# Reordering the first half of an eight-core layer: loads, key turning and row maxima

## What was changed

It touches `project` and the part of the score maxima that block 0 uses; the attention and the output code keep their order. Loads are queued in another order, the rows of `x_fold` among the `x_t` tiles. Keys and queries are multiplied by cosine and sine and rotated as they come from the projection, and the head's rstd is multiplied in last, by the operation that also writes both doubled halves, in place of ScalarE's doubling copy. The squares of the keys are taken on VectorE; the additions of epsilon go from GpSimd to VectorE and ScalarE. The folds of units 0 and 1 stand ahead of the first evacuation. The context unit is handled fourth, not third. A gate or Fourier projection can be queued in four parts, and the maxima of block 0 are taken unit by unit, each waiting for its own unit of keys and query part, between such parts. Gate rows are accumulated among these maxima. The same queues are rewritten on all engines; the diff is cut to its core.

```diff
+KEY_ORDER = (0, 1, 2, FT, 3)
+PARTS = 4
...
+MAX_FIRST = [(qt, kc) for e, kcs in ((0, (0, 1, 2, 4)), (1, (0, 1, 2, 4))) for kc in kcs for qt in (e, e + 2)] + [(qt, 3) for qt in (0, 2, 1, 3)]
...
         def load_rows(at):
+            if at == 1:
+                sp.wait_ge(s.m, 2)
+            elif at >= ROW_SLOTS:
+                sp.wait_ge(s.acc, 4 * (at - ROW_SLOTS) + 2)
             sp.dma_start(k.xf[at % ROW_SLOTS][:], d["x_fold"][ROW_ORDER[at]]).then_inc(s.xf[at % ROW_SLOTS], 16)
 
-        def load_rope(first, last, loaded):
-            sp.dma_start(k.rope[:, first:last], d["rope"][:, first:last]).then_inc(loaded, 16)
-
-        def load_mod(j, part):
+        def load_rope():
+            sp.dma_start(k.rope[:], d["rope"]).then_inc(s.rope, 16)
+
...
+        load_mod(0)
+        load_mod(1)
+        load_mod(2)
+        load_xt(0)
+        load_small()
+        load_mod(3)
+        load_xt(1)
+        load_key_weights()
+        load_xt(2)
+        load_xt(3)
+        load_rows(0)
         load_xt(4)
         load_xt(5)
-        sp.wait_ge(s.mod_row, 1)
-        for j in range(4, 8):
-            load_mod(j, 0)
         load_xt(6)
+        load_rows(1)
         load_xt(7)
-        load_rows(0)
+        load_mod(4)
+        load_mod(5)
         load_xt(8)
         load_xt(9)
-        load_rope(0, ROPE_SPLIT, s.rope)
-        sp.wait_ge(s.m, 2)
-        load_rows(1)
+        load_mod(6)
+        load_mod(7)
         load_xt(10)
         load_xt(11)
+        load_rope()
         load_rows(2)
-        for i in range(12, KT):
-            load_xt(i)
-        load_rope(ROPE_SPLIT, KT, s.rope_late)
-        sp.dma_start(k.w_q[:], d["w_query"]).then_inc(s.w_q, 16)
-        sp.wait_ge(s.acc, 2)
+        load_xt(12)
+        load_xt(13)
         load_rows(3)
-        sp.wait_ge(s.x_tr, KD // 2)
+        load_xt(14)
+        load_xt(15)
+        load_rows(4)
+        load_xt(16)
+        load_xt(17)
         load_gate(0)
+        load_query_weights()
         load_gate(1)
-        sp.wait_ge(s.acc, 6)
-        load_rows(4)
-        sp.dma_start(k.coef[:], d["coef"]).then_inc(s.coef, 16)
-        sp.wait_ge(s.kv, NG)
+        load_fourier()
         load_gate(2)
-        sp.wait_ge(s.q_proj, OT)
         load_gate(3)
+        load_coef()
         load_gate(4)
-        sp.wait_ge(s.acc, 10)
-        sp.dma_start(k.w_f[:], d["w_fourier"]).then_inc(s.w_f, 16)
-        for n in range(5, GATES):
-            load_gate(n)
-        sp.wait_ge(s.gate_zero, 1)
-        sp.wait_ge(s.k_tr, UNITS)
-        sp.dma_start(k.gate_acc[0:1, :], d["b_mod"][0:1, 2 * D:3 * D]).then_inc(s.gate_bias, 16)
-        for c in range(KD):
-            load_mod_gate(c)
+        load_gate(5)
+        load_gate_bias()
...
-            pool.wait_ge(s.square, 4 * at + 4)
-            nc.gpsimd.tensor_scalar(k.stat_eps[:, t, :], k.stat[:, t, :], 1.0 / D, EPS, ALU.mult, ALU.add).then_inc(s.eps, 1)
...
         token_rstd(0)
-        pool.wait_ge(s.gains, 1)
-        pool.wait_ge(s.rope, 16)
+        token_rstd(1)
+        set_ones()
         rope_gain(0, ROPE_SPLIT, 1)
-        key_unit(0)
-        token_rstd(1)
-        key_unit(1)
-        token_rstd(FT)
-        pool.wait_ge(s.rope_late, 16)
         rope_gain(ROPE_SPLIT, SEQ // P, 1)
         rope_gain(SEQ // P, KT, 0)
+        key_unit(0)
+        token_rstd(FT)
+        key_unit(1)
+        token_rstd(2)
+        key_unit(2)
+        weight_low(0)
         key_unit(FT)
-        pool.wait_ge(s.v, CTX_UNIT + 1)
-        nc.gpsimd.memset(k.keys[HD:HD + 1, :, 1, :].bitcast(F32), 1.0).then_inc(s.ones, 1)
-        pool.wait_ge(s.ones, 1)
-        token_rstd(2)
-        query_rstd(0)
-        weight_low(0)
-        key_unit(2)
         token_rstd(3)
         weight_low(1)
+        key_unit(3)
...
-        def key_double(t):
-            act.wait_ge(s.k_rot, KEY_ORDER.index(t) + 1)
-            rot = k.k_rot[:, 0:unit_tiles(t)]
-            nc.scalar.activation(rot[:, :, :, 1, :], rot[:, :, :, 0, :], ACT.Copy).then_inc(s.k_dup, 1)
-
...
+        squares(0)
+        squares(1)
+        fold_scale(0)
+        fold_scale(1)
         mod_copy(1)
-        squares(0, range(0, 2))
         mod_copy(2)
-        squares(0, range(2, 4))
-        act.wait_ge(s.bias, 1)
-        nc.scalar.activation(k.bias_bc[:].rearrange("p s n -> p (s n)"), bank[7], ACT.Copy).then_inc(s.bias_c, 1)
-        fold_scale(0)
-        key_squares(0)
-        squares(1)
-        key_double(0)
-        fold_scale(1)
-        key_squares(1)
+        channel_copy(0)
+        channel_copy(1)
+        bias_copy()
         context_weights()
+        squares(FT)
+        own_normed()
         key_high(0)
-        squares(FT)
-        key_double(1)
-        own_normed()
+        squares(2)
...
+            dve.wait_ge(s.evac, evacuated(t))
+            nc.vector.tensor_tensor(k.k_sq[:, 0:n, :], k.kv[:, 0:n, 0:KV_W], k.kv[:, 0:n, 0:KV_W], ALU.mult).then_inc(s.k_sq, 1)
             dve.wait_ge(s.k_sq, v + 1)
             if v:
                 dve.wait_ge(s.hrstd, v)
             nc.vector.reduce_sum(stat, k.k_sq[:, 0:n, :].rearrange("p e (h d) -> p (e h) d", h=HKV), X_AXIS).then_inc(s.hsum, 1)
-
...
+        def rotate(by_cos, by_sin, turned, at):
+
+            dve.wait_ge(turned, at + 2)
+            nc.vector.tensor_tensor(halves(by_cos, 0), halves(by_cos, 0), halves(by_sin, 1), ALU.subtract).then_inc(turned, 1)
+            nc.vector.tensor_tensor(halves(by_cos, 1), halves(by_cos, 1), halves(by_sin, 0), ALU.add).then_inc(turned, 1)
+            dve.wait_ge(turned, at + 4)
+
...
+        def key_turn(t):
+
+            v, n = KEY_ORDER.index(t), unit_tiles(t)
...
+            dve.wait_ge(s.rope_gain, 1 if 4 * t < ROPE_SPLIT else 2)
+            cos, sin = (k.rope[:, 4 * t:4 * t + 4, i, :].unsqueeze(2).broadcast_to([P, 4, HKV, HD]) for i in range(2))
+            nc.vector.tensor_tensor(k.k_sin[:], keys, sin, ALU.mult).then_inc(s.k_cs, 1)
+            nc.vector.tensor_tensor(k.k_cos[:], keys, cos, ALU.mult).then_inc(s.k_cs, 1)
+            rotate(*(b[:].rearrange("p e h d -> p (e h) d") for b in (k.k_cos, k.k_sin)), s.k_cs, at)
 
...
+            rot = k.k_rot[:, 0:n].rearrange("p e h t d -> p (e h) t d")
+            turned = k.k_cos[:, 0:n].rearrange("p e h d -> p (e h) d").unsqueeze(2).broadcast_to([P, n * HKV, 2, HD])
+            rstd = k.hrstd[:, 0:n * HKV].unsqueeze(2).unsqueeze(3).broadcast_to([P, n * HKV, 2, HD])
+            nc.vector.tensor_tensor(rot, turned, rstd, ALU.mult).then_inc(s.k_rot, 1)
 
...
+        scale_query_gain()
+        fold_pairs(0)
+        fold_add(0)
+        fold_pairs(1)
+        fold_add(1)
+        shift_columns()
         evacuate(0)
-        fold_pairs(0)
         head_sums(0)
-        fold_add(0)
         key_rotate(0)
         evacuate(1)
-        fold_pairs(1)
         head_sums(1)
+        key_rotate(1)
         key_low(0)
-        fold_add(1)
-        key_rotate(1)
+        evacuate(2)
+        fold_pairs(2)
+        head_sums(2)
+        fold_add(2)
+        key_rotate(2)
         key_low(1)
-        own_low()
         evacuate(FT)
         head_sums(FT)
         key_rotate(FT)
-        evacuate(2)
+        own_low()
+        evacuate(3)
+        key_low(2)
+        head_sums(3)
+        fold_pairs(3)
         query_sums(0)
-        head_sums(2)
-        key_low(FT)
         query_rotate(0)
-        fold_pairs(2)
-        key_rotate(2)
-        fold_add(2)
-        evacuate(3)
-        query_sums(1)
-        head_sums(3)
-        key_low(2)
-        fold_pairs(3)
-        query_rotate(1)
         key_rotate(3)
         query_low(0)
+        query_sums(1)
+        key_low(FT)
+        max_reduce(nc, k, s, dve, 0, 0)
+        fold_add(3)
+        query_rotate(1)
+        max_reduce(nc, k, s, dve, 0, 1)
         query_low(1)
-        fold_add(3)
+        max_reduce(nc, k, s, dve, 0, 2)
+        query_low(2)
+        max_reduce(nc, k, s, dve, 0, 3)
         key_low(3)
-        query_low(2)
         query_low(3)
-        for u in range(8):
-            max_reduce(nc, k, s, dve, 0, u)
-        for c in range(KD):
-            z_shift(c)
-            if c % 2:
-                max_reduce(nc, k, s, dve, 0, 8 + c // 2)
-        for u in range(12, MAX_USES):
-            max_reduce(nc, k, s, dve, 0, u)
-            if u in (15, 17):
-                gate_row(nc, k, s, dve, (u - 15) // 2)
+        max_reduce(nc, k, s, dve, 0, 4)
...
-            pe.wait_ge(s.k_dup, v + 1)
+            pe.wait_ge(s.k_rot, v + 1)
...
+        keys_values(0, 0)
+        keys_values(0, 1)
+        keys_values(1, 0)
+        keys_values(1, 1)
+        keys_values(2, 0)
+        keys_values(2, 1)
+        keys_values(3, 0)
+        keys_values(3, 1)
+        keys_values(4, 0)
         mod_rows(0)
-        key_value_tile(3, 0)
         mod_columns(0)
-        key_value_tile(3, 1).then_inc(s.kv, 1)
         bias_rows()
-        key_value_tile(4, 0)
+        keys_values(4, 1)
         bias_broadcast()
```

(290 more changed lines are left out.)

220 lines of the change are left out of this document (122 added, 98 removed).

## The computation

```python
# D_MODEL 1024, SEQ 2048, CTX_LEN 256, HEAD_DIM 64, 8 query heads, 2 key heads
def rmsnorm(x, g):
    y = x * lax.rsqrt(jnp.mean(x * x, axis=-1, keepdims=True) + EPS)
    return y * g

shift, scale, gate = jnp.split(silu(c) @ w_mod + b_mod, 3, axis=-1)
shift_c, scale_c, gate_c = jnp.split(silu(c_ctx) @ w_mod + b_mod, 3, axis=-1)
h = rmsnorm(x, norm_g) * (1 + scale) + shift
hc = rmsnorm(ctx, norm_g) * (1 + scale_c) + shift_c
pc_kv = hc @ w_in[:, K0:GA0]                      # context keys and values
p = h @ w_in
q = apply_axial_rope(rmsnorm(heads(p[Q0:K0]), q_g), cos, sin)
k = apply_axial_rope(rmsnorm(heads(p[K0:V0]), k_g), cos, sin)
attn = blocked_gqa(q, concat(k, k_ctx), concat(v, v_ctx))
y = concat(attn * silu(ga), fourier_mix(fu, w_f) * silu(gf))   # fft2 over positions and channels, then w_f
out = rmsnorm(x + gate * (y @ w_o), final_g)
```

## Where the time went without the edit

| | |
|---|---|
| median of 3 runs | 375.85 us (373.52 to 377.38) |
| the profiled execution's own time | 372.32 us |
| its span, slowest core (core 2) | 370.5 us |
| spans of the eight cores | 360.5 to 370.5 us |
| TensorE matmuls busy | 297.0 us (80%) |
| VectorE busy | 196.0 us (53%) |
| GpSimd busy | 132.4 us (36%) |
| ScalarE busy | 130.1 us (35%) |
| read from HBM | 53.97 MB |

### One profiled run, no edit

One profiled execution on the slowest core, in us unless ns is written; L12 is line 12 of the kernel. 1 busy time (PEld: TensorE's weight loads), 2 busy tenths in 40 slices (PEclk: granted clock), 3 DMA queues, 4 the chain that ended last, 5 costly groups with the idle time before them and its releaser, 6 DMA issues.

```text
span 370.5 us, 3581 instructions; the slowest of 8 cores (360.5 to 370.5 us)
## 1 busy us (share of the span) xinstructions
PE 297.0 (80%) x1341; PEld 213.4 (58%) x1341; DVE 196.0 (53%) x272; ACT 130.1 (35%) x204; POOL 132.4 (36%) x87
## 2 busy tenths in 40 slices
PE   0669999979379970916859999999799789799990
PEld 0147877868267420906858788864554444455680
DVE  1010000784713189996523464867576495695845
ACT  1021005757251691703312301363253343444221
POOL 0000000642700777370520400398077177388100
PEclk9999999998667885666767888899699999999996
DMA  6999999999609400090280033199601400000002
GB/s 176 311 338 338 339 336 314 334 345 333 208 0 264 163 29 28 1 305 35 66 266 12 0 111 117 29 305 307 211 0 48 181 0 0 0 2 0 1 2 113
DMA packets 12309, 55.26 MB, mean 149 GB/s; under 512 B 1115, under 2 KB 1539, under 8 KB 11140
## 3 DMA queue, kind: packets, MB, share of 16 engines
q1 hardware_dynamic: 11204, 50.83, 42.4%
q0 software_dynamic: 1088, 4.19, 3.8%
HBM read 53.97 MB, written 1.05 MB: 149 GB/s over the span
## 4 chain that ended last, share of the span: by engine, by line
PE 50%; issue 13%; DVE 13%; DMA 9%; POOL 8%; ACT 5%; SPq 1%; DVEq 0%; POOLq 0%; ACTq 0%
PE bank_pair L920 10%; PE bank_pair L1420 6%; DMA xt<-in_x_t 5%; PE bank_pair L999 5%; DMA w_mod<-in_w_mod 4%; POOL prob_sum L1201 4%; PE bank_pair L86 4%; PE bank_pair L1139 4%; PE bank_pair L88 3%; PE bank_pair L87 3%; PE bank_pair L1407 3%; PE bank_pair L1408 3%; ACT square L458 2%; PE bank_pair L952 2%; DVE folded L682 2%
## 5 line engine op out<-in xcount | busy, mean ns | idle before, releaser
L920 PE MATMUL bank_pair<-w_kvs,xt 128*128 128x256 f32 x256 | 62.1, 405 | 3.3 <-DMA xt<-in_x_t 2.0
L1146 DVE TENSOR_REDUCE chunk_max<-bank_pair 128x1 f32<-128x512 f32 (+1 forms) x80 | 49.3, 635 | 26.3 <-PE bank_pair L1139 25.8
L920 PEld LDWEIGHTS bank_pair<-w_kvs,xt 128*128 128x128 f32 x256 | 51.7, 204 | 13.1 <-issue 3.7
L1251 ACT ACTIVATE prob<-bank_pair 128x1024 f32<-128x1024 f32 x36 | 36.7, 1026 | 58.0 <-PE bank_pair L1408 57.9
L1201 POOL TENSOR_TENSOR prob_sum<-prob_sum,prob 128x1024 f32<-128x1024 f32 x20 | 51.1, 2556 | 9.3 <-DVE prob_sum L1201 6.7
L1139 PE MATMUL bank_pair<-keys,q_hilo 128*128 128x512 f32 (+1 forms) x80 | 35.5, 449 | 2.8 <-DVE chunk_max L1146 2.4
L1407 PE MATMUL bank_pair<-q_hilo,keys 128*128 128x512 f32 x72 | 31.5, 437 | 5.6 <-DVE q_negm L1168 5.6
L1420 PE MATMUL bank_pair<-prob,v 128*64 128x512 f32 x144 | 32.7, 598 | 0.0
L407 POOL TENSOR_TENSOR w_lo<-w_raw,w_hi 128x1024 fp32r<-128x1024 f32 x8 | 18.9, 2372 | 36.7 <-ACT w_hi L524 36.6
L377 POOL TENSOR_SCALAR stat_eps<-stat 128x4 f32<-128x4 f32 x5 | 4.4, 881 | 72.2 <-ACT square L458 72.0
L1408 PE MATMUL bank_pair<-q_negm,keys 65*128 65x512 f32 x72 | 29.9, 415 | 0.0
(11 more groups left out here) (157 smaller groups left out, 513.8 us busy)
## 6 DMA issues: line engine op xcount, KB each, us to landing
xf<-in_x_fold SPq DMA_DIRECT2D x5, 2048.0 KB, 22.5
xt<-in_x_t SPq DMA_DIRECT2D x18, 512.0 KB, 17.3
w_mod<-in_w_mod SPq DMA_DIRECT2D x8, 1024.0 KB, 15.7
w_raw<-in_w_gates SPq DMA_DIRECT2D x8, 512.0 KB, 5.1
w_gate<-in_w_mod SPq DMA_DIRECT2D x8, 512.0 KB, 5.5
w_o_hi<-in_w_o POOLq DMA_DIRECT2D x4, 1024.0 KB, 17.0
w_o<-in_w_o SPq DMA_DIRECT2D x2, 2048.0 KB, 14.2
w_q<-in_w_query SPq DMA_DIRECT2D x1, 2048.0 KB, 17.1
```

Of the source, the lines that this page charges most:

```text
L920: last = nc.tensor.matmul(kv_tile(g)[:, e, :], k.xt[i % XT_SLOTS][:, c, :], weights[:, c, :], start=(c == 0), stop=(c == KD - 1))
L1146: nc.vector.reduce_max(k.chunk_max[:, qt, kc:kc + 1], max_bank(k, b, u)[:, 0:MAX_CHUNKS[kc]], X_AXIS).then_inc(s.max_free, 1)
L1251: nc.scalar.activation(k.prob[J % PROBS][:], score_out(J)[:], ACT.Exp).then_inc(s.exp, 1)
```

## Measured

Run time went down by 8.8%.

The changed kernel takes 342.69 us (median of 4 runs, 342.13 to 343.10) against 376.62 us for the kernel before in the same job. The ratio is 0.9121, with a 95% interval of 0.9056 to 0.9186, or about 33 us less by the ratio and 33.9 us between the two medians. The profiled execution took 342.93 us; its slowest core is core 7, with a span of 341.0 us, and the eight spans lie between 334.2 and 341.0 us.

What follows compares the result with a forecast made beforehand. The prediction took TensorE to be bound by loads to about 90 us, then by small-step waits; about 20 us from waits plus 8 more, against some 3, gave 25 us, so 375.85 becomes 351 us, range 336 to 365.

Steps and rivals of the forecast that it cites:

- What bounds the front: First 230 us: TensorE fed by loads to about 90 us, then a chain of small steps that TensorE waits for.
- the longest wait, 11.1 us: TensorE's wait in the front that the prediction put down to the first doubled keys: 11.1 us.
- The sum: Over the front: about 20 us from waits plus 8 more, against some 3 us on VectorE, giving 25 us.
- the three waits of 26.5 us: TensorE after about 90 us: first doubled keys 11.1, own rows 6.5, last query parts 8.9 us; about 20 to go.
- the other gaps and the clock together: Stretches 100-110, 140-150, 160-170 us, 19.9 us without a matmul, and matmuls at 0.50 to 0.61: 8 us more saved.
- The 3 us that I charged for squares and wider stores on VectorE: Estimated cost against the gain, on VectorE in the front: some 3 us.
- The clock: Front matmuls would no longer run at 0.50 to 0.61; counted within the 8 us, without its own size.
- The reasons that I named first: Front: rotation not awaiting rstd, ScalarE's doubling off the chain, gates and maxima filling gaps; no separate sizes.
- the sentence on rows that arrive earlier: Front: earlier rows let folds and squares fall into time when VectorE stood still; no separate size.
- The way to the other side: Key tiles: late rows hold VectorE, PSUM stays full, TensorE stops; 383 us; chance 0.07 for slower by over 1%.

## Afterwards

### Why the prediction was right, and where its parts were not

The time, 342.69 us, lies in the range of 336 to 365 us and the direction is right. The gain was about 33 us, and I had summed 25. The part of the kernel that gains was named rightly, but most of the reasons that I gave for the gain were not its cause, so that the number came near is in part luck.

**The main cause.** The gain is idle time of TensorE in the first half, taken away by bringing the last two of the five units of rows (units 2 and 3) forward at both ends at once, in the queue of loads and in the queues of the engines that use them. Before, their loads were issued at 78.9 and 110.8 us and their squares began at 124.1 and 134.4 us; after, 62.3 and 82.3 us, and 97.0 and 109.9 us. The two ends hang together through the three row buffers: the last load needs the buffer that the fold of unit 1 frees, and this fold ended at 94.5 us before and at 63.9 us after. With those two loads alone queued late (issued at 90.0 and 118.7 us), the changed kernel took 363.3 us, not 342.7. With the loads left early, but the context unit third again and the squares of these rows behind it, it took 355.0 us. All loads in the old order under the new queues gave 379.9 us, and the new order of the loads under the old queues 382.1 us, where the kernel before took 375.5. In the latter the last two loads were not early at all: they waited for late folds and were issued at 93.2 and 111.5 us. So neither half is a gain by itself. The two partial losses, 20.6 and 12.3 us, come near 33 us together, but they delay the same work, and their sum proves no division.

**What bounds the front: right in substance, wrong in one place.** I said that from about 90 us a chain of small steps holds TensorE, and that VectorE is full in two stretches between 140 and 170 us while TensorE stands. TensorE's idle time fell by 29.3 us (73.5 to 44.2 us), its work stayed at 297 us, and the part behind the front kept its length (141 us for 140.5). With the last units' squares late again, TensorE had 3.59 and 4.92 us of work in the two stretches of 10 us from 140 us on. But I put the longest wait, 11.1 us, down to the first doubled keys. It stood at 147.8 us, before the keys of unit 2; the first keys were transposed at 86.2 us without a wait. The work on this unit started with its late squares, at 124.1 us.

**The sum: near in its terms.** Of the three waits of 26.5 us I expected 20 us to go. All three vanished, and a wait of 3.1 us for the bias columns and 2.3 us more for modulation weights (12.3 for 10.0) came in their place, which leaves 21.1 us. The rest of TensorE's idle time fell by 8.2 us, and I had taken 8 for the other gaps and the clock together. The 3 us that I charged for squares and wider stores on VectorE did not show in TensorE's idle time; on VectorE they are 1.2 us of busy time (196.0 to 197.2 us). The remaining distance to 33 us lies in the executions: the two profiled ones are 29.4 us apart (372.32 and 342.93 us), the medians 33.9 us.

**The clock: no part of the gain.** I expected matmuls that no longer run at 0.50 to 0.61 to give time back. They did where the gaps closed, and other stretches lost it: the slowest core ran from 80 to 150 us at 0.81, and the key and value matmuls took 434 ns each, where they had taken 405. The busy time of TensorE is the same to 0.2 us. In the two profiled executions the gain is idle time, and none of it is clock.

**The reasons that I named first: mostly not the cause.** I listed the rotation that no longer waits for the rstd, ScalarE's doubling that leaves the chain, and maxima that fill gaps. With the old rotation and doubling in the new order the kernel took 343.2 us, and at a like clock it may be about 3 us behind. With all maxima back at their late places it took 346.2 us, some 4 to 5 us behind at a like clock, with TensorE waiting 6.3 us for reductions instead of 2.5. Only the sentence on rows that arrive earlier, "so folds and squares fall into the time in which VectorE stood still", names the cause, and it is half of it. It has the rows leading to early folds; it leaves out that the early folds in turn free the buffers for the last rows, and that the squares of units 2 and 3 had stood behind the context unit in ScalarE's queue. The additions moved off GpSimd were not tried alone.

**The way to the other side was a true danger.** I wrote that late rows, in strict queues with the folds ahead, would stop TensorE, and the kernel would take 383 us. The changed kernel escapes it by its load order. With the old loads under the new queues exactly this came: ScalarE waited 56.8 us for rows, TensorE 13.3 us for the bias columns behind the folds and 11.7 us for the own rows behind the squares, and it took 379.9 us.

What stays open: how many microseconds the early folds of the first two units bring, which were not moved alone, what the two late loads would cost at just their old times, and whether in the run with the context unit third it is the unit's place or the place of the squares that cost the 12.3 us, since both moved.

### What to carry to other kernels

A load and the instruction that uses it are one change: in queues that run strictly in order, moving only one of them can lose what both together gain (382.1 and 379.9 us for one, 342.7 us for both, 375.5 us for none). Where the buffers are fewer than the loads, check when each load was really issued: a load moved up in the queue still waits for the instruction that frees its buffer. Before believing that a shorter chain of steps will pay, look at what the first step of the late unit waited for. Here it was an unrelated unit ahead of it in ScalarE's queue, and a load that waited for a buffer and then for weights queued ahead of it.

### What the runs showed of the hardware

I had not expected the clock to weigh as much as it does between cores of one execution. In the run with the old rotation, core 4 and core 7 ran the same program in the same execution, with spans of 342.6 and 323.5 us and mean granted clocks of 0.886 and 0.963. The cores differed in neighbouring pairs: from 80 to 120 us cores 2, 3, 4 and 5 stood at 0.81, and cores 0, 1, 6 and 7 at 1.00. The stretch from 100 to 120 us of core 4:

```profile
100.00:120.00 20.00, 20.00 (x90) 17.32 (x89) 16.01 (x22) 17.36 (x29) 7.26 (x5) 0.81 0.55 161
```

and of core 7:

```profile
100.00:120.00 20.00, 18.75 (x76) 13.02 (x74) 18.57 (x27) 13.56 (x22) 12.96 (x8) 1.00 0.81 289
```

The first has a TensorE that is never idle at 0.81; the second, at 1.00 (2.4 GHz), has gaps, and is ahead. The 19 us between the spans are more than half of what the change brought. In the profiled execution all eight cores of the changed kernel had mean clocks of 0.880 to 0.894, while four cores of the kernel before were at 0.914 or above and four at 0.868 to 0.872. No run here shows which matmuls bring the limit on.
